# The low half of the rotary query padded with 64 rows of zeros, so that it multiplies the whole stacked rotary key

### What does this kernel compute?

```python
q_pe = rope(q_pe, cos[None, :, None, :], sin[None, :, None, :])   # 64 channels per head
k_pe = rope(k_pe, cos[None], sin[None])                           # 64 channels, shared by all heads
...
s = (jnp.einsum('bqhd,bkhd->bhqk', qn_b, k_nope)                  # 128 channels per head
     + jnp.einsum('bqhd,bkd->bhqk', qp_b, k_pe)).astype(jnp.float32) * scale
p = jax.nn.softmax(s, axis=-1)
```

### What was edited?

The tile `qp_lo` gets 128 partitions in place of 64. VectorE writes the subtraction into its rows 0 to 63 as before, and zeros into rows 64 to 127 in every unit, by a memset issued right after the subtraction for `qn_lo`. The fifth score matmul takes all 128 rows of `qp_lo` and of `kpeT`.

```diff
-        qp_lo = sb("qp_lo", TAIL + 6 * K, [ROPE, 2, SEQ], F32R)
+        qp_lo = sb("qp_lo", TAIL + 6 * K, [P, 2, SEQ], F32R)
...
                             pe.matmul(y, qp_hi[:, hh, tok(t)], kpeT[:, :], start=False, stop=False)
-                            ins = pe.matmul(y, qp_lo[:, hh, tok(t)], kpeT[0:ROPE, :], start=False, stop=True)
+                            ins = pe.matmul(y, qp_lo[:, hh, tok(t)], kpeT[:, :], start=False, stop=True)
...
-                    for ready, hi, lo, bank in ((qn_hi_ready, qn_hi, qn_lo, bA), (qp_hi_ready, qp_hi[0:ROPE], qp_lo, bC[0:ROPE]),
+                    for ready, hi, lo, bank in ((qn_hi_ready, qn_hi, qn_lo, bA), (qp_hi_ready, qp_hi[0:ROPE], qp_lo[0:ROPE], bC[0:ROPE]),
                                                 (kn_hi_ready, kn_hi, kn_lo, bB)):
                         dve.wait_ge(ready, unit1)
                         ins = dve.tensor_tensor(lo, bank.rearrange("p (a b) -> p a b", a=2), hi.bitcast(F32), ALU.subtract)
+                        if lo is qn_lo:
+                            dve.memset(qp_lo[ROPE:P, :, :].bitcast(F32), 0.0)
                     ins.then_inc(qk_lo_ready, 1)
```

### What does the profiler show before the change?

How to read it: one execution, slowest core, us unless ns; L and a number is a source line. 1 busy time by engine, 2 the same in 40 slices (tenths; PEclk the granted TensorE clock), 3 DMA queues, 4 the chain that set the end, 5 groups by cost and what they waited for, 6 DMA issues and landing times.

```text
span 2837.2 us, 36574 instructions
## 1 busy us (share of the span) xinstructions
PE 2750.8 (97%) x12751; PEld 2294.9 (81%) x12751; DVE 1496.6 (53%) x1541; ACT 1173.4 (41%) x1372; POOL 196.1 (7%) x225
## 2 busy tenths in 40 slices
PE   5999999999999999999999999999999999999993
PEld 4877888888888888888888888888888888888883
DVE  6666456654545464545455544445454444654555
ACT  4344445443434343433444444444444444533331
POOL 3441001100000000100000000000000000000002
PEclk9999999999999999999999999999999999999997
DMA  7676643466666666666666666666666656666663
GB/s 183 182 248 202 193 134 121 138 187 182 184 184 190 175 205 187 176 190 184 190 178 195 191 194 185 195 182 199 185 200 192 189 183 202 205 223 212 219 217 98
DMA packets 276748, 530.51 MB, mean 187 GB/s; under 512 B 18205, under 2 KB 35177, under 8 KB 276632
## 3 DMA queue, kind: packets, MB, share of 16 engines
q1 hardware_dynamic: 269184, 508.62, 59.6%
q0 software_dynamic: 6944, 20.02, 2.5%
q10 hardware_dynamic: 504, 0.36, 0.1%
HBM read 520.46 MB, written 8.47 MB: 186 GB/s over the span
## 4 chain that ended last, share of the span: by engine, by line
PE 94%; DVE 3%; DMA 2%; issue 1%; ACT 0%; SPq 0%; POOL 0%; DVEq 0%; ACTq 0%
PE acc L463 30%; PE acc L465 30%; PE acc L464 30%; DMA w_raw<-in_w_in 1%; DVE w_lo L883 1%; DMA x_sb<-in_x 1%; PE bank L552 1%; PE bank L602 1%; PE bank L586 0%; DVE resid L1234 0%; DVE resid L1238 0%; PE bank L570 0%; PE bank L537 0%; PE bank L532 0%; PE bank L544 0%
## 5 line engine op out<-in xcount | busy, mean ns | idle before, releaser
L883 DVE TENSOR_TENSOR w_lo<-w_raw,w_hi 128x1024 fp32r<-128x1024 f32 (+2 forms) x992 | 1191.2, 1209 | 1139.7 <-ACT w_hi L696 1133.9
L696 ACT ACTIVATE w_hi<-w_raw 128x1024 fp32r<-128x1024 f32 (+2 forms) x992 | 1008.6, 1025 | 1164.5 <-PE acc L465 1106.9
L463 PE MATMUL acc<-w_hi,oper_hi 128*128 128x512 f32 (+1 forms) x3328 | 1299.6, 391 | 12.6 <-DVE w_lo L883 10.3
L465 PE MATMUL acc<-w_hi,oper_lo 128*128 128x512 f32 (+1 forms) x3328 | 1287.2, 387 | 0.0
L464 PE MATMUL acc<-w_lo,oper_hi 128*128 128x512 f32 (+1 forms) x3328 | 1285.5, 386 | 0.0
L463 PEld LDWEIGHTS acc<-w_hi,oper_hi 128*128 128x128 f32 x3328 | 626.8, 188 | 137.8 <-DVE w_lo L883 8.9
L465 PEld LDWEIGHTS acc<-w_hi,oper_lo 128*128 128x128 f32 x3328 | 626.3, 188 | 127.0
L464 PEld LDWEIGHTS acc<-w_lo,oper_hi 128*128 128x128 f32 x3328 | 627.2, 188 | 122.0
L463 PE MATMUL acc<-w_hi,am_hi 128*128 128x512 f32 x256 | 99.6, 389 | 0.0
L464 PE MATMUL acc<-w_lo,am_hi 128*128 128x512 f32 x256 | 99.6, 389 | 0.0
L465 PE MATMUL acc<-w_hi,am_lo 128*128 128x512 f32 x256 | 99.6, 389 | 0.0
(11 more groups left out here) (191 smaller groups left out, 1280.2 us busy)
## 6 DMA issues: line engine op xcount, KB each, us to landing
w_raw<-in_w_in SPq DMA_DIRECT2D x672, 512.0 KB, 3.8
w_raw<-in_w_out SPq DMA_DIRECT2D x128, 512.0 KB, 3.7
w_raw<-in_w_o_mla SPq DMA_DIRECT2D x64, 512.0 KB, 3.6
w_raw<-in_w_o_dswa SPq DMA_DIRECT2D x32, 512.0 KB, 3.7
w_raw<-in_w_q_b SPq DMA_DIRECT2D x32, 384.0 KB, 3.4
w_raw<-in_w_in SPq DMA_DIRECT2D x32, 288.0 KB, 3.0
w_raw<-in_w_kv_b SPq DMA_DIRECT2D x32, 256.0 KB, 2.8
x_sb<-in_x SPq DMA_DIRECT2D x8, 512.0 KB, 12.0
```

The source lines that it names most:

```text
L463: pe.matmul(y, hi[:, k, tok(t)], wh, start=first, stop=False)
L465: ins = pe.matmul(y, lo[:, k, tok(t)], wh, start=False, stop=last)
L696: act.activation(w_hi[:, n % RING, 0:w], w_raw[:, n % RING, 0:w], ACT.Copy).then_inc(w_hi_ready, 1)
L883: dve.tensor_tensor(w_lo[:, n % RING, 0:w], w_raw[:, n % RING, 0:w], w_hi[:, n % RING, 0:w].bitcast(F32), ALU.subtract).then_inc(w_lo_read ...
```

### How long did it take before?

| what | value |
|---|---|
| time, median of 3 runs | 2836.73 us |
| the profiled execution's own time | 2838.96 us |
| its span, first to last instruction | 2837.2 us |
| TensorE busy | 2750.8 us (97%) |
| VectorE busy | 1496.6 us (53%) |
| ScalarE busy | 1173.4 us (41%) |
| GpSimd busy | 196.1 us (7%) |
| share of TensorE in the chain that ended last | 94% |
| mean granted TensorE clock | 0.991 |
| DMA rate over the span | 187 GB/s |

### Faster or slower?

Run time stayed within half a per cent, down by 0.35%.

The changed kernel takes 2826.31 us, the median of 7 runs (2824.63 to 2827.14); the kernel before took 2836.13 us in its 7 runs beside it (2834.41 to 2837.5). The ratio is 0.9965 with a 95% interval of 0.9954 to 0.9976: 9.8 us less, or between 6.8 and 13.1 by the interval. The forecast was 2824.3 us.

What follows compares the result with a forecast made beforehand. The prediction took TensorE to bound the kernel where the change acts. Closing the gaps in 32 score groups saves 12 to 12.8 us and the memsets add nothing: 2836.7 - 12.4 = 2824.3 us, range 2821.5 to 2831.

Steps and rivals of the forecast that it cites:

- TensorE is the bound there, so a gap closed is time gained: In the 175 us holding all score matmuls TensorE is busy 174.73 us, so a gap there goes straight into the end.
- 0.38 to 0.40 us for each 64-row matmul, from the longer steps into it and out of it: Score groups of five matmuls: constant row count makes each 0.38 to 0.40 us shorter, 12 to 12.8 us over 32 groups.
- The zeros cost no streaming time: Fifth score matmul: the zeros add no columns, so no streaming time.
- The memset stays off TensorE: Eight VectorE memsets, where VectorE idles 0.39 us each: chain pushed at most about 0.3 us per memset, nothing reaching TensorE.
- Nothing but the gaps enters the sum (2836.7 - 12.4): Whole kernel: only the closed score gaps count, 12.4 us off 2836.7 us, giving 2824.3 us.
- The way to the other side: Score gaps belong to key and accumulator operands; memsets delay weight splits by 5.5 us, so 2842 us; slower given 0.03.

### Why was the prediction right, and the step that it left out?

The main cause is that TensorE no longer changes its row count in the middle of the score matmuls. The stretch that holds the attention units took 179.2 us before and 166.6 us after, 12.6 us less, or 0.394 us for each of the 32 matmuls that had 64 rows. The whole kernel gained less, 9.8 us (2836.13 to 2826.31 us), because its end grew by 1.9 us.

- **TensorE is the bound there, so a gap closed is time gained: held.** The 12.6 us come through unbroken: from the last attention unit to the last product it is 2212.1 us before and after.
- **0.38 to 0.40 us for each 64-row matmul, from the longer steps into it and out of it: held.** With the same 32 matmuls of 64 rows put next to each other in pairs, so that the row count changes half as often, the units took 172.9 us and the kernel 2829.89 us against 2836.1. That is 6.3 us less in the units, half of their gain, with no matmul made taller. A short matmul as such is not dear; a change costs about 0.2 us each way, half of it as a late start and half behind it, because the weight load starts only together with its matmul. The Trainium skill, on the page "TensorEngine Tiling (Array Packing)", section "Key Properties", says that "Changing tiling mode (not just tile) drains the TensorE"; the trace agrees that a change between 128 and 64 rows costs time, 0.21 us from start to start where it is 0.12 without one. That the array drains, as the prediction read it, no record shows by itself.
- **The zeros cost no streaming time: held.** The fifth matmul takes 280 ns with 128 rows, like its neighbours, and the next one starts 0.12 us after it; with 64 rows it took 384 ns.
- **The memset stays off TensorE: held.** It takes 485 ns where VectorE waited 0.39 us anyway; with the memset put in and the matmul left at 64 rows the units took 179.3 us.
- **Nothing but the gaps enters the sum (2836.7 - 12.4): missed.** The prediction priced the memsets by the engine time that they take, and left out that three more instructions in VectorE's program (one in each of its three copies of the unit) move everything behind them. A pause of VectorE, read as a wait for its next instructions since nothing else on record holds it there, moved from behind the third operation of the final norm (0.58 us) to ahead of the first (2.53 us there, by the chain of waits 2.66 us from the last statistic). It ends at nearly the same moment, 8.7 us after the last product starts before and 8.4 us after the change, so what is lost is the three operations, 2.2 us, that VectorE did ahead of it. In the end of the kernel TensorE is done, and VectorE is the bound, so this counts: 45.7 us from the last product to the end, for 43.8. With the zeros written by ScalarE, so that VectorE's program kept its length, the end took 43.8 us again. With nothing but three tiny memsets put ahead of VectorE's loops in the kernel before, it took 45.8. The sum by the traces is -12.6 + 1.9 = -10.7 us; the measured 9.8 us, between 6.8 and 13.1 by its interval, fits that, and can't be told from the 12.4 of the forecast either. It is the traces that tell them apart.
- **The way to the other side, that the gaps belong to the key and accumulator operands and that the memsets delay the splits of the weights in full (2842 us): fell.** With the same key tile and accumulators, and 128 rows throughout, the gaps are gone; and the memsets alone left the units at 179.3 us.

The profiled spans differ by 12.4 us, just what was forecast. That is chance: the start of the one execution was 1.7 us shorter, and the starts of six traces range from 399.1 to 403.3 us.

### What carries over to other kernels?

Where TensorE is the bound, look for matmuls with fewer rows between full ones. Here one with 64 rows cost two changes of row count, 0.39 us together, more than three times the 0.12 us that a matmul of 256 columns takes in the stream; padding it with zeros to the common row count bought that back, and putting the short ones next to each other in pairs bought half of it. Take the price from the distances between starts, not from busy time, which overlaps. And when an edit adds instructions to an engine, look at the places where that engine waits for its program ("issue" in the chain): here three instructions more moved one such place three operations earlier in the final norm, and on the path at the end of the kernel that cost 1.9 us. The pause ended at nearly the same moment either way, so what counted was how much work stood ahead of it.

### What did the runs show of the hardware that was not expected?

VectorE pauses at one place of its program in the final norm. In the kernels that give VectorE as many instructions as before it stands behind the third operation and lasts about 0.6 us; in those with three instructions more it stands ahead of the first and lasts 2.5 to 2.7 us. In all six kernels, three with the short pause and three with the long one, one packet of an instruction queue is moved 1.7 to 1.9 us before VectorE goes on (2785.8 and 2787.53 us after the change, 2800.3 and 2802.08 before), and VectorE goes on 8.4 to 8.7 us after the last product starts. That VectorE waits for this packet is inferred from the order, and not shown by a recorded dependence. The Trainium skill, on the page "Runtime: NRT & Kernel Launch", section "Instruction fetch mechanics", has the engine's sequencer fetch its program in blocks and calls the cost of a block's boundary "mostly hidden". If the pause is such a boundary, which no run here shows, it was not hidden here, and cost 1.9 us more in the one place than in the other.

An operation of 128x512 in the final norm took VectorE 0.75 us before GpSimd started on the same tile, and 1.6 to 2.6 us while GpSimd worked; no run left GpSimd's share out, so that GpSimd is the reason is read from the times alone. It does not explain the 1.9 us: eight operations are slow before the change and eight after it.

Changing the columns instead of the rows left no gap. The transposes of the rotary query have 64 columns and stand between transposes of 128; this is the kernel before, four transposes to a line, and from 396.64 to 397.51 us each takes 0.11 us, with no step at either edge:

```profile
396.64 0.60 PE L517 MATMUL bank<-ident,q_sb 128*128 128x128 f32 x4
397.07 0.60 PE L521 MATMUL bank<-ident,q_sb 128*64 128x128 f32 x4
397.51 0.60 PE L525 MATMUL bank<-ident,k_sb 128*128 128x128 f32 x4
```
